# A chunked state-space scan whose groups are overlapped through second buffers

### Which function is being tuned?

```python
xg = x * dt                                                        # per head
cb = einsum('bclgn,bcsgn->bcgls', cc, bc)                          # per group and chunk
decay = exp(where(causal, a_cum[..., :, None] - a_cum[..., None, :], -inf))
y_diag = einsum('bcgls,bcgrls,bcsgrp->bclgrp', cb, decay, xg)
states = einsum('bcsgn,bcgrs,bcsgrp->bcgrpn', bc, decay_end, xg)
h = h * chunk_decay + states                                       # chunk after chunk
y_off = einsum('bclgn,bcgrpn,bcgrl->bclgrp', cc, h_prev, exp(a_cum))
y = y_diag + y_off + x * d
```

### Which lines change?

A second pair of buffers `xdt[1]`, `xde[1]` is laid over the residual `hT`, which is therefore loaded a second time, in four transfers among the weight loads of the out projection. With it x of group g+1 is turned inside the loop over the pairs of group g, one chunk for each pair, into the bank of `G[2..3]` that holds no product of the state just then: chunk 0 behind the products of pair 0, the others between the product with the decays and the product with the state. VectorE's multiplications by dt follow there. B of the next group is turned before the last pair's products, and the decays are made one pair ahead across the border of groups. Within a pair's `seg_sums` both small products come first. ScalarE's loop is the same, written over pairs.

```diff
-    xdt = at("xdt", [P, NCH, 512], q0)
-    xde = at("xde", [P, NCH, 512], q0 + 8192)
+    xdt = [at(f"xdt{i}", [P, NCH, 512], (q0, O_H)[i]) for i in range(2)]
+    xde = [at(f"xde{i}", [P, NCH, 512], (q0, O_H)[i] + 8192) for i in range(2)]
...
                 load(i)
+                j = i - BLOCK0["out"] - RING
+                if j in (1, 3, 5, 7):
+                    sp.dma_start(hT[:, j - 1:j + 1, :], x_t[:, j - 1:j + 1, :]).then_inc(in_x[j // 2], 16)
...
         def x_turn(g, c):
             if c == 0:
                 pe.wait_ge(sil, 8 + 4 * (g + 1))
-                pe.wait_ge(dex_s, 1)
                 pe.wait_ge(br_rows, 2)
-            if c >= 2:
-                pe.wait_ge(xd_s, g * NCH + c - 1)
-            elif g:
-                pe.wait_ge(sg_s, 8 * g)
+            if g == 0:
+                dst = W[c % 2]
+                if c >= 2:
+                    pe.wait_ge(xd_s, c - 1)
+            else:
+                n = 4 * (g - 1) + c
+                dst = G[2 + (n + 1) % 2]
+                if c == 0:
+                    pe.wait_ge(h_s, NCH * g)
+                else:
+                    pe.wait_ge(y_s, n)
...
+        x_turn(0, 2)
+        x_turn(0, 3)
+        seg_sums(0)
+        pe.wait_ge(taken, 2 * NCONV)
         for g in range(NG):
-            if g:
-                x_turn(g, 0)
-                x_turn(g, 1)
-                b_turn(g)
-            x_turn(g, 2)
-            x_turn(g, 3)
-            seg_sum(8 * g)
-            seg_sum(8 * g + 1)
-
-            pe.wait_ge(taken, 2 * NCONV)
             if g:
                 pe.wait_ge(y_s, 4 * g)
             for c in range(NCH):
                 pe.wait_ge(xe_s, g * NCH + c + 1)
-                pe.matmul(G[c][:, :], btok[:, c, :], xde[:, c, :], start=True, stop=True).then_inc(st_mm, 1)
+                pe.matmul(G[c][:, :], btok[:, c, :], xde[g % 2][:, c, :], start=True, stop=True).then_inc(st_mm, 1)
             for q in range(4):
                 n = 4 * g + q
-                if n >= 2:
-                    pe.wait_ge(y_s, n - 1)
-                if q < 3:
-                    seg_sum(2 * n + 2)
-                    seg_sum(2 * n + 3)
+                if q == 3 and g + 1 < NG:
+                    b_turn(g + 1)
+                if n + 1 < NPAIR:
+                    seg_sums(n + 1)
                 pe.wait_ge(md_s, 2 * n + 2)
                 if q < 2:
                     pe.wait_ge(h_s, g * NCH + q + 1)
+                else:
+                    pe.wait_ge(y_s, n - 1)
                 for c in range(NCH):
                     for e in range(2):
                         ins = pe.matmul(G[n % 2][64 * e:64 * e + 64, c * P:(c + 1) * P],
-                                        xdt[:, c, (2 * q + e) * 64:(2 * q + e) * 64 + 64],
+                                        xdt[g % 2][:, c, (2 * q + e) * 64:(2 * q + e) * 64 + 64],
                                         dec[:, (2 * n + e) % 4, c * P:(c + 1) * P], start=True, stop=True)
...
+                if q and g + 1 < NG:
+                    x_turn(g + 1, q)
                 pe.wait_ge(h_s, g * NCH + (3 if q == 0 else 4))
+                if q and g + 1 < NG:
+                    pe.wait_ge(xd_s, NCH * (g + 1) + q)
                 for c in range(1, NCH):
                     ins = pe.matmul(G[2 + n % 2][:, c * P:(c + 1) * P], hst[:, c - 1, q * P:(q + 1) * P],
                                     bcT[:, 4 + g, c * P:(c + 1) * P], start=True, stop=True)
                 ins.then_inc(yo_mm, 1)
+                if q == 0 and g + 1 < NG:
+                    x_turn(g + 1, 0)
...
+        x_dt(0, 2)
+        x_dt(0, 3)
+        decayed_cb(0)
+        decayed_cb(1)
         for g in range(NG):
-            x_dt(g, 2)
-            x_dt(g, 3)
...
-            decayed_cb(8 * g)
             if g:
                 v.wait_ge(fin_out, 16 * g)
...
-                if c < 3:
+                if c in (1, 2):
                     decayed_cb(8 * g + c + 1)
-            ssd_out(4 * g)
-            for n in range(4 * g + 2, 4 * g + 4):
-                decayed_cb(2 * n)
-                decayed_cb(2 * n + 1)
-                ssd_out(n - 1)
+            for q in range(4):
+                n = 4 * g + q
+                if q and n + 1 < NPAIR:
+                    decayed_cb(2 * n + 2)
+                if q and g + 1 < NG:
+                    x_dt(g + 1, q)
+                if q and n + 1 < NPAIR:
+                    decayed_cb(2 * n + 3)
+                ssd_out(n)
+                if q == 0 and g + 1 < NG:
+                    x_dt(g + 1, 0)
             if g == 0:
                 sample_conv(17, NCONV)
...
-            if g + 1 < NG:
-                x_dt(g + 1, 0)
-                x_dt(g + 1, 1)
-            ssd_out(4 * g + 3)
...
                 v.wait_ge(rp_s, 2 * p + h + 1)
+                if p == h == 0:
+                    for i in range(4):
+                        v.wait_ge(in_x[i], 32)
```

More of the change, by code:

```diff
@@ L485, in _ @@
                 pool.wait_ge(xd_s, g * NCH + c + 1)
-                pool.tensor_tensor(r8(xde[:, c, :]), r8(xdt[:, c, :]), hb(deb, c, g), ALU.mult).then_inc(xe_s, 1)
+                if g >= 2 and c == 0:
+                    pool.wait_ge(st_mm, NCH * (g - 1))
+                pool.tensor_tensor(r8(xde[g % 2][:, c, :]), r8(xdt[g % 2][:, c, :]), hb(deb, c, g), ALU.mult).then_inc(xe_s, 1)
         def page(n, cache, dst, i, s):
@@ L593, in x_turn @@
                 pe.wait_ge(sil, 8 + 4 * (g + 1))
-                pe.wait_ge(dex_s, 1)
                 pe.wait_ge(br_rows, 2)
-            if c >= 2:
-                pe.wait_ge(xd_s, g * NCH + c - 1)
-            elif g:
-                pe.wait_ge(sg_s, 8 * g)
+            if g == 0:
[9 more added lines that the diff above has]
+                    pe.wait_ge(y_s, n)
             for q in range(4):
-                ins = pe.transpose(W[c % 2][:, q * P:(q + 1) * P], yT[:, 4 * g + q, c * P:(c + 1) * P], cc(C_ID))
+                ins = pe.transpose(dst[:, q * P:(q + 1) * P], yT[:, 4 * g + q, c * P:(c + 1) * P], cc(C_ID))
             ins.then_inc(tr_mm, 1)
@@ L606, in b_turn @@
             if g:
-                pe.wait_ge(eb_s, 4 * g)
+                pe.wait_ge(eb_s, 4 * g - 1)
             else:
@@ L612, in b_turn @@
             ins.then_inc(bt_mm, 1)
+            if g:
+                pe.wait_ge(eb_s, 4 * g)
             for c in range(NCH):
@@ L622, in _, with seg_sums @@
         gemm("xbc", aH, aL, tiles=(22, 24))
-        def seg_sum(k):
-            n, e = k // 2, k % 2
-            if k == 0:
+        def seg_sums(n):
+            if n == 0:
                 pe.wait_ge(ac_s, 1)
                 pe.wait_ge(mk_s, 1)
[L630 to L634, removed]
-                else:
[L636 to L645, removed]
@@ L647, in _ @@
-        for g in range(NG):
-            if g:
-                x_turn(g, 0)
-                x_turn(g, 1)
-                b_turn(g)
-            x_turn(g, 2)
-            x_turn(g, 3)
-            seg_sum(8 * g)
-            seg_sum(8 * g + 1)
-            pe.wait_ge(taken, 2 * NCONV)
+            if n % 4 == 0:
+                pe.wait_ge(bt_s, n // 4 + 1)
+            elif n % 4 == 1:
+                pe.wait_ge(cb_s, n // 4 + 1)
+            else:
+                pe.wait_ge(eb_s, n - 1)
+            for e in range(2):
+                pe.matmul(W[2 + n % 2][64 * e:64 * e + 64, P:SEQ], sel[0:96, 2 * n + e:2 * n + e + 1].broadcast_to([96, 64]),
+                          acR[0:96, P:SEQ], start=True, stop=True)
@@ new lines, in seg_sums @@
+            for e in range(2):
+                k = 2 * n + e
+                if n == 0:
+                    pe.wait_ge(xd_s, 3 + e)
+                else:
+                    pe.wait_ge(sg_s, k - 1)
+                pe.matmul(W[e][:, :], sel[0:96, k:k + 1].broadcast_to([96, P]), acR[0:96, :], start=True, stop=False)
+                pe.matmul(W[e][:, :].rearrange("p (c l) -> p c l", c=NCH), mkb[:, :],
+                          idb[:, :].unsqueeze(1).broadcast_to([P, NCH, P]), start=False, stop=True).then_inc(sg_mm, 1)
@@ L1079, in _, with b_copies @@
         ahead(NCONV + 3)
-        for g in range(NG):
+        def b_copies(g):
             sc.wait_ge(bt_mm, g + 1)
@@ L1086, in _ @@
             A(cbg[:, g % 2, :, :].rearrange("p c l -> p (c l)"), W[3][:, :], ACT.Copy).then_inc(cb_s, 1)
[L1087 to L1099, removed]
+        for n in range(NPAIR):
+            if n % 4 == 0:
+                b_copies(n // 4)
+            for k in range(2 * n, 2 * n + 2):
+                sc.wait_ge(sg_mm, k + 1)
+                if k >= 4:
+                    sc.wait_ge(yd_mm, k - 3)
+                for c in range(NCH):
+                    ins = A(dec[:, k % 4, c * P:(c + 1) * P], W[k % 2][:, c * P:(c + 1) * P], ACT.Exp,
+                            bias=nac[:, c * NH_SSD + k:c * NH_SSD + k + 1])
+                ins.then_inc(sg_s, 1)
+            if n >= 2:
+                sc.wait_ge(y_s, n - 1)
```

(23 more changed lines are left out.)

### What does the profiler show before the change?

How to read it: one execution, slowest core, us unless ns; L and a number is a source line. 1 busy time by engine, 2 the same in 40 slices (tenths; PEclk the granted TensorE clock), 3 DMA queues, 4 the chain that set the end, 5 groups by cost and what they waited for, 6 DMA issues and landing times.

```text
span 1644.0 us, 29586 instructions
## 1 busy us (share of the span) xinstructions
PE 1549.9 (94%) x12192; PEld 1466.2 (89%) x12192; DVE 945.7 (58%) x1583; ACT 715.9 (44%) x1591; POOL 33.6 (2%) x52
## 2 busy tenths in 40 slices
PE   7999788986999999999999999999988999999997
PEld 6999555985899999999999988888878999999997
DVE  6678687799636752255446868863145752245445
ACT  5435445889435541134224435663255541134221
POOL 0000010000000000000000000000000000000000
PEclk8999899998899999999999999998579999999998
DMA  4222100564221322222222124443221222222221
GB/s 152 79 78 91 40 21 14 206 231 180 77 88 67 116 90 78 103 94 99 87 82 91 65 96 149 142 137 132 79 78 52 103 91 91 89 105 91 78 103 53
DMA packets 46087, 160.13 MB, mean 97 GB/s; under 512 B 5122, under 2 KB 7554, under 8 KB 45954
## 3 DMA queue, kind: packets, MB, share of 16 engines
q1 hardware_dynamic: 41346, 141.47, 24.7%
q0 software_dynamic: 4608, 16.78, 3.1%
HBM read 142.07 MB, written 16.16 MB: 96 GB/s over the span
## 4 chain that ended last, share of the span: by engine, by line
PE 77%; DVE 11%; ACT 5%; DMA 4%; issue 2%; SPq 0%; DVEq 0%; ACTq 0%
PE GP L509 17%; PE GP L510 17%; PE GP L511 17%; PE WP L509 5%; PE WP L510 5%; PE WP L511 5%; PE WP L900 2%; DMA sssm<-hs 1%; DMA hs<-ssm_in 1%; PE GP L851 1%; DVE wL L1387 1%; PE GP L662 1%; PE WP L873 1%; DMA wraw<-wblk 1%; ACT wH L1006 1%
## 5 line engine op out<-in xcount | busy, mean ns | idle before, releaser
L509 PE MATMUL GP<-hidH,wH 128*128 128x260 f32 x1408 | 414.0, 294 | 4.6 <-DVE hidL L1581 4.6
L509 PE MATMUL GP<-aH,wH 128*128 128x260 f32 x1376 | 396.9, 288 | 19.1 <-ACT zs L1141 6.6
L510 PE MATMUL GP<-hidL,wH 128*128 128x260 f32 x1408 | 402.0, 286 | 0.0
L511 PE MATMUL GP<-hidH,wL 128*128 128x260 f32 x1408 | 401.1, 285 | 0.0
L510 PE MATMUL GP<-aL,wH 128*128 128x260 f32 x1376 | 392.7, 285 | 0.0
L511 PE MATMUL GP<-aH,wL 128*128 128x260 f32 x1376 | 392.3, 285 | 0.0
L1387 DVE TENSOR_TENSOR wL<-wraw,wH 128x1024 fp32r<-128x1024 f32 x216 | 260.7, 1222 | 96.6 <-ACT wH L1006 96.2
L1006 ACT ACTIVATE wH<-wraw 128x1024 fp32r<-128x1024 f32 x216 | 225.3, 1053 | 151.7 <-DMA wraw<-wblk 151.1
L509 PEld LDWEIGHTS GP<-aH,wH 128*128 128x128 f32 x1376 | 262.9, 191 | 23.4 <-issue 10.3
L509 PEld LDWEIGHTS GP<-hidH,wH 128*128 128x128 f32 x1408 | 269.3, 191 | 10.1 <-DVE hidL L1581 5.5
L510 PEld LDWEIGHTS GP<-hidL,wH 128*128 128x128 f32 x1408 | 269.6, 192 | 1.6 <-issue 1.2
(11 more groups left out here) (278 smaller groups left out, 2196.1 us busy)
## 6 DMA issues: line engine op xcount, KB each, us to landing
wraw<-wblk SPq DMA_DIRECT2D x216, 512.0 KB, 3.4
hs<-ssm_in SPq DMA_DIRECT2D x16, 512.0 KB, 3.6
sssm<-hs SPq DMA_DIRECT2D x16, 512.0 KB, 3.9
ktile<-kcache POOLq DMA_DIRECT2D x16, 512.0 KB, 3.5
vtile<-vcache POOLq DMA_DIRECT2D x16, 512.0 KB, 4.0
hT<-x_t SPq DMA_DIRECT2D x4, 520.0 KB, 5.3
kt_out<-kT SPq DMA_DIRECT2D x4, 520.0 KB, 5.0
vt_out<-vT SPq DMA_DIRECT2D x4, 520.0 KB, 5.1
```

The costliest lines, as they stand in the source:

```text
L509: pe.matmul(out, lh, rh, start=first, stop=False)
L510: pe.matmul(out, lh, rl, start=False, stop=False)
L511: return pe.matmul(out, ll, rh, start=False, stop=last)
```

### How long did it take before?

| | |
|---|---|
| Time, median of 3 runs | 1647.05 us (1646.98 to 1648.12) |
| Profiled execution: time / span | 1645.69 us / 1644.0 us |
| Busy share of the span: PE, DVE, ACT, POOL | 94%, 58%, 44%, 2% |
| Scan, first states to last pair written | 191.2 to 288.3 us |
| Stretch 228 to 248 us: PE, DVE, ACT, POOL busy | 18.19, 15.35, 9.83, 4.09 of 20.00 us |
| Granted TensorE clock in 228 to 248, 266 to 288 us | 1.00, 0.92 of full speed |

### What was expected?

No engine is full in the scan, so TensorE's gaps decide: 2 us more in each of two groups, about 1 in the first, 0.4 in the last, some 5 us; 1651.5 us, range 1645 to 1657.

### Faster or slower?

New time over old: 1.0054, so slower.

The kernel took 1655.27 us (median of 5 runs, 1652.76 to 1656.47) against 1646.98 us before: a ratio of 1.0054, 95% interval 1.0038 to 1.0069. It is slower by some 8 us. The profiled execution took 1652.76 us, the fastest of the five, and its span is 1651.1 us against 1644.0.

A forecast was written before the change was run, and what follows sets the result against it.

The forecast's parts named there:

- about 2.3 us at the border: At a group's end TensorE's states wait for a decay product and the last pair's output: a new gap of about 2.3 us.
- 1.0 ahead of the first turn: Middle of TensorE's in-order queue: the next group's first turn waits for the fourth state's bank, about 1.0 us idle.
- 1.7 for the third chained state: Ahead of the first product with the state: the existing 1.43 us gap stays and grows by 0.3 us.
- where 2 were forecast: TensorE's gaps in each of two groups: about 5.1 us where 3.1 stood, 2 us more.
- TensorE's own work of about 21 us: In a scan group of 24.05 us, about 21 us is TensorE's own work, which the change keeps.
- For the first group about 1 us: First group of the scan: loses only about 1 us, because the sample convolution is hidden behind the states.
- For the last group 0.4 us more: Last group of the scan: loses about 0.4 us.
- a denser queue might keep it up: Scan, rival: denser queue keeps the clock up (last states 5.13, not 3.43 us), new gaps covered; about 1641 us; faster 0.17.
- The convolution is hidden behind the states: First group: the sample convolution runs behind the states, so the group loses only about 1 us.
- The reload of the residual had slack: The residual's second load, behind the scan: has slack; no time was added for it.

### Why was the prediction right, and what it left out?

**Main cause.** The change fixes an order of TensorE's queue that leaves the engine without work at two places in each group, at the border and behind the states, where the order before had work or shorter waits. In the third group, at full clock before and after, its idle time grew from 3.25 to 6.1 us. Shown by moving work alone: with nothing but the spreads of the next group's second pair (1.26 us) put into the wait at the border, that group's idle time fell to 3.7 us and the kernel took 1647.82 us, 0.9999 of the kernel before (0.9982 to 1.0016), instead of 1.0054 (1.0038 to 1.0069), with the second buffers, the reload and all turns in place. This made up for the loss; it did not undo it where it was largest. In the trace the second group still took 29.8 us, against 24.05 before, and the third and last took less than before (23.25 against 24.05 us, 17.49 against 21.80).

**The waits were forecast nearly to size, the sum partly by luck.** The forecast read the new waits from the rows: about 2.3 us at the border, 1.0 ahead of the first turn, 1.7 for the third chained state. They were 2.56, 1.08 and 1.82. With a further small one, idle time in a middle group grew by 2.9 us where 2 were forecast. The forecast also held that the change keeps TensorE's own work of about 21 us; it fell from 20.75 to 19.59 us, so the group grew by only 1.6. The two errors nearly cancel. For the first group about 1 us was forecast and 0.95 came (28.37 against 27.42), but that agreement is luck: its clock was 0.85 of full speed against 0.93, and at 0.97, with the waits filled, it took 26.35 us, less than before. For the last group 0.4 us more was forecast; it took 0.25 us less (21.55 against 21.80), both partly at half clock.

**The term that was missing is the clock.** The forecast let the clock speak only for the change: a denser queue might keep it up. The opposite came. In the profiled execution the longer waits were followed by half clock: the states behind the 2.56 us took 5.40 us in the second group and 5.37 in the last against 3.70 in the third, and 230 to 236 us ran at 0.50 throughout. The second group grew by 5.8 us where 2 were forecast. Two added edits part this: with the waits filled by products that nobody reads, few enough to end before the waits do, it took 27.31 us instead of 29.81, so 2.5 us are the clock's; a held write, told below, makes 1.7, and the order's waits the 1.6 of the third group. With these fillings the scan took 99.2 us against 105.4. In all four kernels with such fillings the granted clock was 1.00 from 196 us to the end of the scan; all five without (this kernel and four variants of it) had half clock in that stretch, and so, once, had the kernel before (0.92 from 266 to 288 us). The Trainium skill, page "TensorE: Matmul & The Clock Gate", section "HAM oscillation — how this bites in real kernels", says that waits (there for transfers) between short bursts of products let the engine throttle, so that each burst starts cold, and advises to restructure the loop. The traces agree in part: in this kernel's scan half clock came with waits or within 1 us behind them, but not with each, since the third group's states took 3.70 us behind the same 2.56 us.

**"The convolution is hidden behind the states" was half wrong.** VectorE's part is hidden. But its output's write stands ahead of the first group's state in the transfer queue, so the second group's first copy of a state started 5.3 us behind its states. Beside half clock this cost nothing more: with that write alone sent early the first product with the state came 9.50 us behind the states, as without. At full clock it is worth 1.7 us: with the waits filled the second group took 27.31 us, and with the write early as well 25.63.

**The reload of the residual had slack,** as forecast: it is sent by 464.1 us and first read at 513.1, and from the end of the scan to the end of the span the traces before and after show 1355.7 and 1355.5 us.

The forecast was 1651.5 us and the time 1655.27, inside the range of 1645 to 1657. The direction and the mechanism, waits in TensorE's queue, held; what was left out, half clock and the held write in the second group, is 4.2 us of the scan's 8.0.

**What stays open** is how much of the 8 us in an ordinary execution is the half clock and how much the waits. In the traces the fillings gave back 6.2 us of scan, and 7.5 with the write early. But the median times of these two kernels, 1652.97 and 1652.39 us (ratios 1.0036, 1.0019 to 1.0053, and 1.0029, 1.0014 to 1.0044), came back by only 3 to 4 us, and the one trace of each is of its fastest and second fastest execution. The clock is not a likely reason: the mean granted clock over a whole execution, as a median of the executions, was 0.955 and 0.954 in these two, 0.951 in this kernel without fillings, and 0.953 to 0.954 in the kernel before. The stretch behind the scan may be one: in the ten traces it took from 1355 to 1364 us. Whether it is longer in the untraced executions, and whether the change has a part in that, the runs do not tell.

### What carries over to other kernels?

When work is moved out of a wait at a border of groups, ask what the in-order queue then has left to issue there: here four turns of x, the turn of B and a pair's spreads were taken from the border, and the wait stood bare. Count the gaps of the engine with the most work, before and after, at full clock, and add a term for the clock that falls behind longer waits. Follow also what waits behind the moved instruction in a shared transfer queue.

### What was not expected of the hardware?

- The same waits brought half clock in one group and not in the next: behind 2.56 us the states took 5.40, 3.70 and 5.37 us in three groups of one execution.
- A float32 product of 128 by 128 by 128 shows as two records of about 0.116 us at full clock (18 products: 36 records, 4.18 us), where a transpose of the same size shows as one.
- The stretch behind the scan varies more than most edits here are worth: in the ten traces the time from the scan's end to the span's end lay between 1355 us (1643.9 - 288.9, with the short fillings) and 1364 us (1657.1 - 293.1, with the long ones), though the edits change nothing in it.
